# Reordering the first loads of a decoder-layer kernel on eight cores

## The diff under test

Three loads move. The constants (691.5 KB) go behind `uqn` and `uqr` in SyncE's queue. The prompt memory, before issued through ScalarE's queue, goes into SyncE's queue behind `up`, ahead of the kept pool rows; its three waits (the place it writes holds the tokens before) go with it, from ScalarE to SyncE. The gathers of the past wait for the landing of the first `up` chunk. The bytes and the arithmetic stay the same.

```diff
@@ SyncE
             stream("cq", 0)
             stream("cq", 1)
+            stream("uqn")
+            stream("uqr")
             sp.dma_start(consts[:, :], a["consts"]).then_inc(sem("consts_in"), 16)
-            for name, i, _ in CHUNKS[INDEX["uqn", 0]:INDEX["pool", 0]]:
-                stream(name, i)
+            stream("uk")
+            stream("up", 0)
+            stream("up", 1)
+
+            sp.wait_ge(sem("x_sqd"), KD)
+            sp.wait_ge(sem("xg_lo"), KD)
+            sp.wait_ge(sem("x_kept"), 4)
+            sp.dma_start(mem, a["mem"]).then_inc(sem("mem_in"), 16)
             sp.dma_start(pool_kept[:, :, :], a["cache_pool"]).then_inc(sem("cache_pool_in"), 16)
             for name, i, _ in CHUNKS[INDEX["pool", 0]:]:
                 stream(name, i)
@@ GpSimd
                 gp.tensor_copy(x_own[:, 2 * k:2 * k + 2, :], X[:, 2 * k:2 * k + 2, O0:NX]).then_inc(sem("x_kept"), 1)
+            arrived(gp, "up", 0)
             for dst, src, name in ((c_past, a["cache_c"], "latents_in"), (r_past[:, :, :], a["cache_r"], "keys_in")):
                 gp.indirect_dma_start(dst.rearrange("p j r -> p (j r)"), None, src,
                                       bass.IndirectOffsetOnAxis(row_ids[:, 0:1], 0)).then_inc(sem(name), 16)
@@ ScalarE
                 act.activation(sq[:, k % NSQ, :], X[:, k, :], ACT.Square).then_inc(sem("x_sqd"), 1)
 
-            act.wait_ge(sem("x_sqd"), KD)
-            act.wait_ge(sem("xg_lo"), KD)
-            act.wait_ge(sem("x_kept"), 4)
-            act.dma_start(mem, a["mem"]).then_inc(sem("mem_in"), 16)
             act.wait_ge(sem("constants_set"), 1)
             act.wait_ge(sem("ss_x"), 1)
```

## The computation

```python
def mixer_inputs(h, pos, w_in, q_norm, w_uq, kv_norm, w_uk):
    u = h @ w_in                                   # split: cq 384 | ckv 256 | kr 64 | up 512
    q = (rmsnorm(cq, q_norm) @ w_uq).reshape(B, T, MLA_HEADS, QK_NOPE + QK_ROPE)
    q_rope = apply_rope(q[..., QK_NOPE:], cos, sin)
    q_lat = jnp.einsum('bthn,rhn->bthr', q[..., :QK_NOPE], w_uk)
    c = rmsnorm(ckv, kv_norm)
    k_rope = apply_rope(kr, cos, sin)
    return q_lat, q_rope, c, k_rope, up
...
    # prompt: causal attention over c, pooling of up; sample: the same over gathered pages
    c_past = cache_kv_latent[l][page_table].reshape(DB, past, KV_LORA)
    kr_past = cache_k_rope[l][page_table].reshape(DB, past, QK_ROPE)
    o_lat = mla_attend_sample(ql, qr, c_past, kr_past, c_n, kr_n)
    sy, sst = pool_mix(us, cache_pool[l], past, w_pool[l], pool_scale[l])
    xs = xs + mixer_out(o_lat, sy, w_uv[l], w_out[l])
    # then cross-attention into memory (prompt: m = rmsnorm(mem); m @ w_mk, m @ w_mv), SwiGLU, final norm
```

## Baseline

| | |
|---|---|
| median of 3 runs (lowest to highest) | 248.39 us (246.6 to 249.6) |
| the profiled execution, its own time | 246.97 us |
| its span on the slowest core, the profile's | 245.0 us |
| spans of the 8 cores | 239.7 to 245.0 us |
| busy: TensorE / VectorE / ScalarE / GpSimd | 194.3 / 200.5 / 72.3 / 16.1 us |
| bytes moved, mean rate | 71.65 MB, 292 GB/s |
| longest wait of VectorE from 20 us on | 8.2 us, for the DMA of `uqn` |
| longest wait of TensorE from 20 to 100 us | 5.5 us, for ScalarE's copies of the keys |
| GpSimd's doubling of the past keys | starts at 35.93 us, takes 2.20 us |
| GpSimd's placing of the kept pool rows | starts at 45.61 us, takes 2.48 us |

### Its profile

One profiled execution on the slowest core, in us unless ns is written; L12 is line 12 of the kernel. 1 busy time (PEld: TensorE's weight loads), 2 busy tenths in 40 slices (PEclk: granted clock), 3 DMA queues, 4 the chain that ended last, 5 costly groups with the idle time before them and its releaser, 6 DMA issues.

```text
span 245.0 us, 6520 instructions; the slowest of 8 cores (239.7 to 245.0 us)
## 1 busy us (share of the span) xinstructions
PE 194.3 (79%) x2619; PEld 170.5 (70%) x2619; DVE 200.5 (82%) x259; ACT 72.3 (30%) x170; POOL 16.1 (7%) x24
## 2 busy tenths in 40 slices
PE   0199966899867996956998986579898898789872
PEld 0056856659352995956877786569798898689862
DVE  0499349788899966967895797869999999999992
ACT  2373251546483043222115401024112122212010
POOL 2135001300200000000000000000000000000300
PEclk9999995899996599997988999958999999999997
DMA  5999999999999749999999929999999999999201
GB/s 85 323 302 333 345 331 318 345 340 336 340 346 334 262 126 276 313 344 348 333 342 344 326 98 314 305 342 338 346 345 340 340 342 334 354 335 316 96 15 43
DMA packets 12189, 71.65 MB, mean 292 GB/s; under 512 B 1728, under 2 KB 2544, under 8 KB 4864
## 3 DMA queue, kind: packets, MB, share of 16 engines
q1 hardware_dynamic: 11232, 66.38, 81.6%
q0 software_dynamic: 784, 3.82, 4.6%
q10 hardware_dynamic: 144, 1.05, 1.2%
HBM read 70.56 MB, written 0.67 MB: 291 GB/s over the span
## 4 chain that ended last, share of the span: by engine, by line
DVE 29%; PE 27%; DMA 17%; issue 16%; ACT 5%; SPq 3%; DVEq 1%; ACTq 0%
DVE ring L1092 17%; DMA ring<-in_w_uqr 12%; PE ps L460 11%; DMA ring<-in_w_end 5%; PE ps L441 5%; PE ps L442 2%; SPq L348 2%; PE ps L447 2%; PE ps L449 1%; PE ps L448 1%; DVE early_place L1092 1%; ACT xg_place L859 1%; DVE xg_place L1092 1%; DVE res_place L1131 1%; DVE res_place L1125 1%
## 5 line engine op out<-in xcount | busy, mean ns | idle before, releaser
L1092 DVE TENSOR_TENSOR ring<-ring 128x2048 bf16<-128x2048 f32 (+5 forms) x51 | 121.1, 2430 | 12.1 <-DMA ring<-in_w_kv 6.3
L441 PE MATMUL ps<-past_place,ring 128*128 128x130 bf16 (+1 forms) x202 | 19.1, 221 | 3.9 <-DVE past_place L1098 1.8
L441 PEld LDWEIGHTS ps<-past_place,ring 128*128 128x128 bf16 x202 | 17.9, 98 | 5.2 <-issue 5.0
L447 PE MATMUL ps<-ring,xg_place 128*128 128x320 bf16 x32 | 10.8, 337 | 11.6 <-DVE xg_place L1099 11.6
L442 PE MATMUL ps<-past_place,ring 128*128 128x65 bf16 (+1 forms) x202 | 18.8, 192 | 0.0
L442 PEld LDWEIGHTS ps<-past_place,ring 128*128 128x128 bf16 x202 | 17.7, 98 | 0.0
L441 PE MATMUL ps<-xg_place,ring 128*128 128x130 bf16 x144 | 13.9, 222 | 2.5 <-DVE ring L1092 2.5
L441 PEld LDWEIGHTS ps<-xg_place,ring 128*128 128x128 bf16 x144 | 13.2, 98 | 3.0 <-issue 3.0
L815 PE MATMUL ps<-res_place,ring 128*128 128x65 f32 x128 | 15.1, 276 | 0.0
L815 PEld LDWEIGHTS ps<-res_place,ring 128*128 128x128 f32 x128 | 14.6, 192 | 0.0
L441 PE MATMUL ps<-h,ring 128*128 128x130 bf16 x112 | 12.3, 235 | 1.8 <-DVE h L1098 1.8
(11 more groups left out here) (286 smaller groups left out, 524.8 us busy)
## 6 DMA issues: line engine op xcount, KB each, us to landing
ring<-in_w_gu SPq DMA_DIRECT2D x16, 1024.0 KB, 12.4
ring<-in_w_down SPq DMA_DIRECT2D x9, 1024.0 KB, 20.1
ring<-in_w_out SPq DMA_DIRECT2D x4, 1024.0 KB, 22.8
ring<-in_w_xq SPq DMA_DIRECT2D x4, 1024.0 KB, 26.7
ring<-in_w_mk SPq DMA_DIRECT2D x4, 1024.0 KB, 19.2
ring<-in_w_mv SPq DMA_DIRECT2D x4, 1024.0 KB, 11.7
ring<-in_w_xo SPq DMA_DIRECT2D x4, 1024.0 KB, 16.7
early_place<-in_w_gu SPq DMA_DIRECT2D x4, 1024.0 KB, 16.5
```

Source lines behind the costliest of these rows:

```text
L441: pe.matmul(out.rearrange("p (e t) -> p e t", e=2), left[0], right[2], start=start, stop=False, skip_group_check=True)
L447: pe.matmul(out, lh, rh, start=start, stop=False, skip_group_check=True)
L1092: dve.tensor_tensor(lo, x, hi, ALU.subtract).then_inc(sem("weights_split"), 1)
```

## Expected

The front was taken to wait for bytes, with DMA full at 336 GB/s: 5.5 us gained there, perhaps half a microsecond more, up to 1 us lost later, some 5 us arriving: 248.4 - 5.1 = 243.3 us, range 240.6 to 246.8.

## Timing with the edit

Change in run time: -0.67%.

| | before | after |
|---|---|---|
| median of 21 runs each | 247.5 us (244.78 to 249.62) | 245.04 us (243.66 to 247.18) |
| ratio of the times, 95% interval | | 0.9933 [0.9907, 0.9959] |
| span of the profiled execution | 245.0 us | 243.1 us |

The change is faster by 0.67%, some 1.7 us (0.0067 of 247.5 us), a third of the 5.1 us that were forecast.

What follows compares the result with a forecast made beforehand.

Steps and rivals of the forecast that it cites:

- The query weights land near 26 us, before VectorE is free for them.: Front: with some 9 us of bytes moved away at 336 GB/s, query weights land near 26 us; VectorE is free at 27.
- The key factor comes 5.6 us sooner.: Front, VectorE: it then needs the keys' root, ready near 31 us, so the key factor comes some 5.6 us earlier.
- TensorE loses a wait of 5.5 us, and that is the gain.: Front, TensorE, whose products end at 33.5 us: its 5.5 us wait goes; gain 5.5 us, perhaps half a microsecond more.
- The gather, memory and pool rows come in time, up to 1 us may be lost.: After the front: gather lands near 50 us, keys doubled and pool rows placed near 56 us; up to 1 us lost.
- The gain reaches the end through the stream.: Weight stream, last chunk waited for 10.70 us: earlier slot releases and a gap near 142 us let some 5 us arrive.
- The stream's dip between 84 and 90 us: Weight stream held by ring slots: share falls to 0.34 there, 4 us lost that earlier releases win back.
- The strongest way to a slower end, a gather of 23 us.: Late gather in a saturated queue takes 23 us or more; TensorE and GpSimd wait past 60 us; 250 us; slower 0.07.

## Review

### Why the prediction was wrong

**The main cause.** The front gained 1.85 us and not 5.5 us, for two reasons: one core's wait was taken for the chip's, and a wait for code stood right behind the wait that went. The forecast took the gain at the front, 5.5 us, from the waits of one core, the slowest of the one profiled execution (another core with the same span of 245.0 us waited 4.4 us). Over the eight cores of that trace TensorE waited for the query weights 0 to 5.5 us, 2.5 us in the mean, and three cores not at all. And where that wait went, another took part of its place: TensorE stalls with no named releaser near its product 335, 1.2 us in the mean before, 2.0 us after. The net, 1.7 us, agrees with the 1.85 us by which VectorE reads the query products sooner and with the ratio of 0.9933 [0.9907, 0.9959]. Of the two the stall took more: with SyncE's queue held back while TensorE ran the query products, the stall was gone and the products were read 4.4 us sooner than before in the mean (37.2 for 41.6 us), with the change as made 1.85 us sooner. The measured 245.04 us lies between the 240.6 and 246.8 us that were given, but with a third of the gain that was forecast.

**The stall is a fetch of code behind data.** With that queue held, no core stalled, and the 16 KB code packet started 0.3 us (mean) after TensorE's product 211 began; with the change as made it started 4.0 us after it. With the pool chunks held only until the query latents were made, the DMA engines were full again during the query products, and the stall still followed the packet: none on the four cores where it started 1.2 to 1.5 us after product 211, 5.3 us on the core where it started 6.8 us after. On the cores of the kernel before that had waited for weights the fetch had been hidden under that wait. The Trainium skill, "Runtime: NRT & Kernel Launch", section "Instruction fetch mechanics", says that each engine's code comes in blocks of 16 KiB, 256 instructions, through a DMA queue of its sequencer, while the current block runs, and that the cost of crossing a block is "mostly hidden". The block size agrees with this trace (21 packets, 0.34 MB, for 2619 products); "hidden" does not here, where 125 short products without a stall take 4.2 to 4.3 us, the DMA share is 0.98 and TensorE stalls 2.0 us in the mean. The same skill, "DMA: Bandwidth & Descriptors", section "Queues, rings and completion order", says that a DMA engine takes turns between its queues packet by packet; no run here shows what in the engines held the code packet for its 4 us.

Step by step:

- *The query weights land near 26 us, before VectorE is free for them.* Right: 24.4 us on the slowest core after, and the split at 28.78 us waits for nothing.
- *The key factor comes 5.6 us sooner.* Right for the one core it was read from (37.17 to 31.03 us on core 1, 6.1 us), wrong as a measure of the chip: in the median core it went from 32.67 to 32.39 us.
- *TensorE loses a wait of 5.5 us, and that is the gain.* This step failed. It is the term of the sum that was mis-sized: 1.85 us at the query products. Core 1 gained 5.3 us, the other seven 0.0 to 3.2 us, and the time is that of the slowest core, now another one. The code fetch that stood right behind the wait was not in the sum at all.
- *The gather, memory and pool rows come in time, up to 1 us may be lost.* Right: the gathered latents land 13.3 us after their issue, GpSimd has doubled the keys and placed the pool rows by 53.3 us, and VectorE wants them at 60.8 us. TensorE and VectorE wait for them on no core.
- *The gain reaches the end through the stream.* True in the mean for the 1.8 us that there were (last reciprocal 239.05 to 237.22 us), not core by core (1.9 us later to 6.1 us sooner). The stream's dip between 84 and 90 us, from which 4 us were to be won back, was read from one core too: its DMA share was 0.34 there, 0.55 in the mean of the eight. Whether 5 us would have arrived was not measured; on core 1 there was little room for it: the first chunk of the memory-key weights landed there at 79 us before (used at 88 us), but at 83.4 us after (used at 86.2 us). With the pool chunks held until the query latents were made, four cores lost their stall (one kept 0.5 us) and then waited 1.2 to 7.8 us for that chunk, and the ratio to the kernel before was 0.9978 [0.9897, 1.0058].
- *The strongest way to a slower end, a gather of 23 us.* It did not come about; the gather became a little faster, 13.3 for 15.2 us.

What stays open: how much of a change at the front arrives at the end. With the query weights put 1.5 MB later the products were read 5.5 us later, and the time rose by a ratio of 1.036, but with an interval of [1.002, 1.070]; on that trace's four cores with a granted clock of 0.92 to 0.93 the last reciprocal came 3.0 us later for 5.6 us at the products.

### What to carry to other kernels

On a kernel over several cores, read the wait that a change removes on every core of the trace, not on the slowest one alone: the largest of eight waits is no estimate of the gain, since the next core sets the time. Then ask what stands right behind the wait; a TensorE wait marked "issue" that falls at the same product on most cores was a code fetch here, and it came out as soon as the data wait that hid it was gone. And when a queue is quieted to help one wait, count the bytes that it then owes later.

### What the hardware showed that was not expected

- In the traces of before and after, a code fetch cost TensorE 0.8 to 4.4 us on the 11 cores where no wait for weights hid it, under full DMA traffic, where 125 short products without a stall take 4.2 to 4.3 us. With SyncE's queue held and the DMA engines idle the same fetch cost no core a wait.
- The core that gained most at the front gave much of it back while TensorE's granted clock was low. On core 1 after, which reads the query products 5.3 us sooner than before, the granted clock was 0.50, its 1.2 GHz level, from 42 to 48 us, after the stretch with the stall; on core 0, after a stall of the same 2.2 us, it was 1.00 there. Two stretches of core 1 after (us, busy by engine, granted clock, DMA share, GB/s):

```profile
36.00:42.00 6.00, 4.52 (x43) 4.44 (x42) 3.57 (x8) 0.60 (x1) 2.01 (x2) 0.69 0.96 330
42.00:48.00 6.00, 6.00 (x18) 3.92 (x18) 3.72 (x8) 3.54 (x10) 0.00 (x0) 0.50 1.01 339
```

  Its lead over before shrank from 5.3 us at the query products to 2.0 us where the pool rows are scaled (60.11 for 62.10 us).
